# The end of a decoder step: residual and sublayer result turned to token rows before the last scaling and addition

## The edit

The last normalization is done per token row. The sums of squares are computed as columns: `acc` and the last squares are the stationary operand and two columns of ones the moving one, so that token `p` of row tile `t` has its sum on partition `p` of column pair `t`. `rstd` is a column per row tile. ScalarE multiplies `oT` by the gain in place, tile by tile, after it has squared it. TensorE transposes the residual and the scaled result, both, into separate PSUM banks; ScalarE copies the turned residual to `y_out`, and VectorE forms `turned result * rstd column + y_out` from PSUM in one instruction of 512 columns, which also is the eviction. The store waits for VectorE alone.

```diff
--- before.py
+++ after.py
@@ -360,6 +360,29 @@
             if g >= 2:
                 act.wait_ge(sq_used, g - 1 + START)
             return nc.scalar.activation(squares(n, k) if len(src.shape) == 2 else chunks(squares(n, k)), src, ACT.Square).then_inc(sq_ready, 1)
+
+        TOKENS = [(slice(P * t, min(P * t + P, T)), min(P, T - P * t)) for t in range(NT + 1)]
+
+        def rstd_columns_scalar(act, n):
+            nc.scalar.preload_act_table_set("natural_log_exp_and_others")
+            sum_ready(act, n)
+            parts = (PS[:, 0, 0:2 * NT], lnv[:, 0:2 * NT], rstd[:, 0:2 * NT]), (PS[0:NS, 0, 2 * NT:2 * NT + 2], lnv[0:NS, 2 * NT:2 * NT + 2], rstd[0:NS, 2 * NT:2 * NT + 2])
+            for sums, ln, _ in parts:
+                ins = nc.scalar.activation(ln, sums, ACT.Ln, bias=EPS_C[0:ln.shape[0], :], scale=1.0 / D)
+            ins.then_inc(ln_ready, 1)
+            act.wait_ge(ln_ready, n + START)
+            for _, ln, out in parts:
+                ins = nc.scalar.activation(out, ln, ACT.Exp, scale=-0.5)
+            ins.then_inc(rstd_ready, 1)
+
+        def sum_columns_tensor(pe, n):
+            pe.wait_ge(sq_used, KT * n - 1 + START)
+            pe.wait_ge(psum_free[0], plan["end"][0] + START)
+            pe.wait_ge(sq_ready, KT * n + START)
+            for t, (cols, w) in enumerate(TOKENS):
+                nc.tensor.matmul(PS[0:w, 0, 2 * t:2 * t + 2], acc[:, cols], ones[:, 0:2], start=True, stop=False, skip_group_check=True)
+                mm = nc.tensor.matmul(PS[0:w, 0, 2 * t:2 * t + 2], squares(n, KT - 1)[:, cols], ones[:, 0:2], start=False, stop=True, skip_group_check=True)
+            mm.then_inc(sq_used, 1)
 
         def rstd_scalar(act, n):
             nc.scalar.preload_act_table_set("natural_log_exp_and_others")
@@ -801,7 +824,9 @@
             for j in range(KT):
                 act.wait_ge(psum_free[j % 2], (k0, k1)[j % 2] + 1 + 8 + j // 2 + 1 + START)
                 square_scalar(act, n, j, oT[:, j, :])
-            rstd_scalar(act, n)
+                if l == 1:
+                    nc.scalar.activation(oT[:, j, :], oT[:, j, :], ACT.Identity, scale=gains[:, n, j:j + 1]).then_inc(y_term, 1)
+            (rstd_columns_scalar if l == 1 else rstd_scalar)(act, n)
 
         HID_EARLY = 5
 
@@ -3274,66 +3299,54 @@
         ys_out = at("s", "ys_out", [NS, D], 0)
         y_full, y_free = [sem("y_full0"), sem("y_full1")], [sem("y_free0"), sem("y_free1")]
         y_stored = sem("y_stored")
-
         y_term, y_made = sem("y_term"), sem("y_made")
-        Y_PARTS = (slice(0, TP // 2), slice(TP // 2, T))
-
-        def y_part(t):
-
-            return 0 if t < NT // 2 else 1
-
-        y_free_last = sem("y_free_last")
-
-        def y_copied(half, t):
-
-            return (y_free_last, t - NT // 2 + 1) if half == 1 and t >= NT // 2 else (y_free[half], t + 1)
-
-        def y_freed(eng, half, t):
-            s, count = y_copied(half, t)
-            eng.wait_ge(s, count + START)
-
-        def y_vector(dve):
-
-            dve.wait_ge(rstd_ready, 8 + START)
-            dve.wait_ge(x_again, 32 + VEC_BEFORE)
-            for p, cols in enumerate(Y_PARTS):
-                for k in range(KT + 1):
-                    q = KT * p + k
-                    if k < KT:
-                        if q >= 2:
-                            dve.wait_ge(y_made, q - 1 + START)
-                        nc.vector.scalar_tensor_tensor(hf[:, q % 2, cols], oT[:, k, cols], gains[:, 7, k:k + 1], rstd[:, cols],
-                                                       ALU.mult, ALU.mult).then_inc(y_term, 1)
-                    if k >= 1:
-                        dve.wait_ge(y_term, q + START)
-                        nc.vector.tensor_tensor(xT[:, k - 1, cols], xT[:, k - 1, cols], hf[:, (q - 1) % 2, cols], ALU.add).then_inc(y_made, 1)
+
+        def y_bank(t, x, half):
+
+            return 4 * ((t + 1) % 2) + 2 * x + half
 
         def y_tensor(pe):
-            pe.wait_ge(ln_ready, 7 + START)
-            for t in range(NT + 1):
-                pe.wait_ge(y_made, KT * (y_part(t) + 1) + START)
+            pe.wait_ge(x_again, 32 + VEC_BEFORE)
+            pe.wait_ge(psum_free[1], plan["end"][1] + START)
+            for t, (cols, w) in enumerate(TOKENS):
+                if t == 1:
+                    pe.wait_ge(ln_ready, 7 + START)
                 for half in range(2):
                     if t >= 2:
-                        y_freed(pe, half, t - 2)
-                    n = P if t < NT else NS
+                        pe.wait_ge(y_free[half], t - 1 + START)
                     for k in range(4):
-                        mm = nc.tensor.transpose(PS[0:n, 2 * (t % 2) + half, P * k:P * k + P], xT[:, 4 * half + k, P * t:P * t + n], ident[:, :])
+                        mm = nc.tensor.transpose(PS[0:w, y_bank(t, 1, half), P * k:P * k + P], xT[:, 4 * half + k, cols], ident[:, :])
                     mm.then_inc(y_full[half], 1)
-
-        def y_copy(eng, halves, copy, ts):
-
+                if t == 0:
+                    pe.wait_ge(y_term, KT + START)
+                for half in range(2):
+                    for k in range(4):
+                        mm = nc.tensor.transpose(PS[0:w, y_bank(t, 0, half), P * k:P * k + P], oT[:, 4 * half + k, cols], ident[:, :])
+                    mm.then_inc(y_full[half], 1)
+
+        def y_place(t, half):
+            n = slice(512 * half, 512 * half + 512)
+            return y_out[:, t, n] if t < NT else ys_out[:, n]
+
+        def y_scalar(act, ts):
             for t in ts:
-                for half in halves(t):
-                    eng.wait_ge(y_full[half], t + 1 + START)
-                    if t < NT:
-                        copy(y_out[:, t, 512 * half:512 * half + 512], PS[:, 2 * (t % 2) + half, :]).then_inc(y_copied(half, t)[0], 1)
-                    else:
-                        copy(ys_out[:, 512 * half:512 * half + 512], PS[0:NS, 2 * (t % 2) + half, :]).then_inc(y_copied(half, t)[0], 1)
+                for half in range(2):
+                    act.wait_ge(y_full[half], 2 * t + 1 + START)
+                    nc.scalar.copy(y_place(t, half), PS[0:TOKENS[t][1], y_bank(t, 1, half), :]).then_inc(y_made, 1)
+
+        def y_vector(dve):
+            dve.wait_ge(rstd_ready, 8 + START)
+            for t, (_, w) in enumerate(TOKENS):
+                for half in range(2):
+                    dve.wait_ge(y_full[half], 2 * t + 2 + START)
+                    dve.wait_ge(y_made, 2 * t + half + 1 + START)
+                    nc.vector.scalar_tensor_tensor(y_place(t, half), PS[0:w, y_bank(t, 0, half), :], rstd[0:w, 2 * t:2 * t + 1],
+                                                   y_place(t, half), ALU.mult, ALU.add).then_inc(y_free[half], 1)
 
         def y_sync(sp):
             for t in range(NT + 1):
                 for half in range(2):
-                    y_freed(sp, half, t)
+                    sp.wait_ge(y_free[half], t + 1 + START)
                 if t < NT:
                     sp.dma_start(io["y_prompt"][0, P * t:P * t + P, :], y_out[:, t, :]).then_inc(y_stored, 16)
                 else:
@@ -3403,7 +3416,7 @@
             gemm_tensor(pe, "out1", 4, 7)
             stats_tensor(pe, 5)
             ff_tensor(pe, 1, 6)
-            stats_tensor(pe, 7)
+            sum_columns_tensor(pe, 7)
             y_tensor(pe)
 
         @block.scalar
@@ -3425,7 +3438,7 @@
             keep_scalar(act, "out1", 5, 7)
             gain_split_scalar(act, 6, 2)
             ff_scalar(act, 1, 6, 7)
-            y_copy(act, lambda t: (0, 1) if t < NT // 2 else (0,), nc.scalar.copy, range(NT + 1))
+            y_scalar(act, range(NT + 1))
 
         @block.vector
         def _(dve):
@@ -3451,7 +3464,6 @@
             add_split_vector(dve, 5, 2, 8)
             ff_vector(dve, 1, 6, 7)
             y_vector(dve)
-            y_copy(dve, lambda t: (1,), nc.vector.tensor_copy, range(NT // 2, NT + 1))
 
 
 # ---- launch: one core; inputs and outputs as the reference has them ----
```

More of the change, by code:

```diff
@@ new lines, in y_tensor @@
+        def y_tensor(pe):
+            pe.wait_ge(x_again, 32 + VEC_BEFORE)
[4 more added lines that the diff above has]
+                for half in range(2):
+                    if t >= 2:
+                        pe.wait_ge(y_free[half], t - 1 + START)
[5 more added lines that the diff above has]
+                for half in range(2):
+                    for k in range(4):
+                        mm = nc.tensor.transpose(PS[0:w, y_bank(t, 0, half), P * k:P * k + P], oT[:, 4 * half + k, cols], ident[:, :])
+                    mm.then_inc(y_full[half], 1)
@@ L3295, in y_vector @@
+        def y_place(t, half):
+            n = slice(512 * half, 512 * half + 512)
+            return y_out[:, t, n] if t < NT else ys_out[:, n]
+        def y_scalar(act, ts):
+            for t in ts:
+                for half in range(2):
+                    act.wait_ge(y_full[half], 2 * t + 1 + START)
```

(27 more changed lines are left out.)

## The program it belongs to

```python
def rmsnorm(x, g):
    x32 = x.astype(jnp.float32)
    y = x32 * lax.rsqrt(jnp.mean(x32 * x32, axis=-1, keepdims=True) + EPS)
    return (y * g.astype(jnp.float32)).astype(x.dtype)

def swiglu(h, w_gate, w_up, w_down):
    return (jax.nn.silu(h @ w_gate) * (h @ w_up)) @ w_down
...
    for l in range(DEPTH):
...
        x = x + rmsnorm(out, norm_g[l, 1])
        h = rmsnorm(x, norm_g[l, 2])
        x = x + rmsnorm(swiglu(h, ffn_w_gate[l], ffn_w_up[l], ffn_w_down[l]), norm_g[l, 3])
    return x, even_new, odd_new
```

## Where the time went without the edit

| what | value |
|---|---|
| time, median of 3 runs | 3332.51 us (3328.19 to 3335.88) |
| the profiled execution: time, span | 3329.75 us, 3328.0 us |
| TensorE busy | 3085.7 us (93%) |
| VectorE busy | 1642.3 us (49%) |
| ScalarE busy | 899.4 us (27%) |
| GpSimd busy | 1458.6 us (44%) |
| mean granted TensorE clock | 0.959 of full speed |
| last matmul of the down projection begins | 3286.47 us |

### One profiled run, no edit

One profiled execution on the slowest core, in us unless ns is written; L12 is line 12 of the kernel. 1 busy time (PEld: TensorE's weight loads), 2 busy tenths in 40 slices (PEclk: granted clock), 3 DMA queues, 4 the chain that ended last, 5 costly groups with the idle time before them and its releaser, 6 DMA issues.

```text
span 3328.0 us, 71372 instructions
## 1 busy us (share of the span) xinstructions
PE 3085.7 (93%) x31308; PEld 2879.3 (87%) x31308; DVE 1642.3 (49%) x2091; ACT 899.4 (27%) x1496; POOL 1458.6 (44%) x1103
## 2 busy tenths in 40 slices
PE   7999988889999999979999798888878999999997
PEld 6989856879999999969999677766768899999996
DVE  5023174138666621354022356788822776664125
ACT  4132254232111111134111345444422311111112
POOL 3333310226777733611333346565533387774321
PEclk8999998899999999988999789999979999999998
DMA  3443553222333242113323212221151223323311
GB/s 99 126 130 106 156 164 88 92 93 64 85 88 104 77 173 88 51 64 137 119 89 106 69 48 88 55 66 47 32 179 63 77 83 86 112 77 131 137 42 61
DMA packets 342463, 312.12 MB, mean 94 GB/s; under 512 B 35335, under 2 KB 303059, under 8 KB 341020
## 3 DMA queue, kind: packets, MB, share of 16 engines
q1 hardware_dynamic: 325706, 275.99, 27.3%
q10 hardware_dynamic: 16466, 31.83, 2.5%
HBM read 212.79 MB, written 94.62 MB: 92 GB/s over the span
## 4 chain that ended last, share of the span: by engine, by line
PE 39%; DVE 7%; issue 4%; ACT 3%; POOL 2%; DMA 0%; ACTq 0%; DVEq 0%; POOLq 0%; SPq 0%
PE PS L521 17%; PE PS L688 12%; PE PS L2776 2%; PE PS L2781 2%; PE PS L2374 1%; PE PS L2843 1%; PE PS L702 1%; DVE act_lo L2508 1%; PE PS L2793 1%; DVE f_B L3240 1%; ACT i_nc L3051 1%; PE PS L2932 1%; POOL f_kk L2718 1%; ACT g_N L3053 0%; PE PS L2772 0%
## 5 line engine op out<-in xcount | busy, mean ns | idle before, releaser
L521 PE MATMUL PS<-act_hi,w_hi 128*128 128x344 f32 x1992 | 640.8, 322 | 42.3 <-DVE act_lo L2147 25.7
L521 PE MATMUL PS<-act_lo,w_hi 128*128 128x344 f32 x1992 | 637.6, 320 | 0.0
L521 PE MATMUL PS<-act_hi,w_lo 128*128 128x344 f32 x1992 | 637.1, 320 | 0.0
L502 POOL CAST w_hi<-w_raw 128x1024 fp32r<-128x1024 f32 (+1 forms) x118 | 126.3, 1070 | 1098.2 <-PE PS L521 579.4
L521 PEld LDWEIGHTS PS<-act_hi,w_hi 128*128 128x128 f32 x1992 | 376.3, 189 | 47.4 <-issue 35.2
L521 PEld LDWEIGHTS PS<-act_lo,w_hi 128*128 128x128 f32 x1992 | 376.3, 189 | 0.0
L521 PEld LDWEIGHTS PS<-act_hi,w_lo 128*128 128x128 f32 x1992 | 376.2, 189 | 0.0
L688 PE MATMUL PS<-T,wq_S 128*128 128x258 f32 x2880 | 365.7, 283 | 0.0
L688 PE MATMUL PS<-act_hi,wq_A 128*128 128x258 f32 x1920 | 364.5, 282 | 0.0
L688 PEld LDWEIGHTS PS<-T,wq_S 128*128 128x128 f32 x2880 | 354.4, 189 | 0.0
L688 PEld LDWEIGHTS PS<-act_hi,wq_A 128*128 128x128 f32 x1920 | 305.4, 190 | 0.0
(11 more groups left out here) (594 smaller groups left out, 6005.7 us busy)
## 6 DMA issues: line engine op xcount, KB each, us to landing
hidd<-hid_out SPq DMA_DIRECT2D x44, 516.0 KB, 3.4
w_raw<-in_ffn_w_gate_dram SPq DMA_DIRECT2D x44, 512.0 KB, 4.8
w_raw<-in_ffn_w_up_dram SPq DMA_DIRECT2D x44, 512.0 KB, 6.0
w_raw<-in_ffn_w_down_dram SPq DMA_DIRECT2D x32, 512.0 KB, 4.2
hid_in<-hidd SPq DMA_DIRECT2D x28, 516.0 KB, 7.3
proj<-stage ACTq DMA_DIRECT2D x24, 516.0 KB, 2.7
xT<-xkeep SPq DMA_DIRECT2D x3, 4128.0 KB, 20.3
rw<-z_st SPq DMA_DIRECT2D x24, 516.0 KB, 2.7
```

The lines of the kernel that those rows point to most:

```text
L502: nc.gpsimd.tensor_copy(w_hi[:, u, 0:kts, :], w_raw[:, u, 0:kts, :]).then_inc(w_hi_done, 1)
L521: mm = nc.tensor.matmul(PS[:, 3 * u + c, 0:CH], w[:, u, kt, :], x[:, kt, CH * c:CH * c + CH], start=(kt == 0 and part == 0), stop=(kt == k ...
```

## On the chip

The edit hardly moved the run time (-0.32%).

| | before | after |
|---|---|---|
| median of 7 runs | 3335.88 us (3328.19 to 3339.82) | 3320.51 us (3311.62 to 3327.25) |
| ratio after to before | | 0.9968, 95% interval 0.9954 to 0.9982 |
| span of the profiled execution | 3328.0 us | 3317.9 us |
| tail: end of the last sum of squares to the end of the span | 38.8 us | 27.9 us |

The kernel is faster by 0.32% (0.18 to 0.46%), 10.7 us by the ratio; the medians lie 15.4 us apart. The executions of one kernel spread over 12 to 16 us, about as much as the gain or more, so what follows is read from the tail alone, in which the traces differ by 38.8 - 27.9 = 10.9 us. The spans differ by 10.1 us; the last sum of squares came 0.8 us later after (3290.01 against 3289.21 us), ahead of the change.

A forecast was written before the change was run, and what follows sets the result against it. Bound: a serial, unoverlapped tail of 38.8 us behind the last products. Sums, first turns, eight tiles, last eviction and store end at 3312.7, 15 us less; 2 us off for the clock leaves 13 us: 3319.5 us, range 3313 to 3328.

The forecast's parts named there:

- The step on the pace of the row tiles: Turns behind the sums: eight tiles at 1.75 us each, PE a little above DVE's 1.5 us, ending at 3308.8.
- The step on the column sums: After the last sum of squares: eighteen two-column matmuls take about the 3.8 us of the twelve before, to 3293.0.
- The term that failed: PE clock in the tail: thin column matmuls may bring one half-clock stretch; 2 us taken off the gain for it.
- The rest of its sum: Tail without clock allowance: sums to 3293.0, first turns to 3294.8, eight tiles to 3308.8, eviction 0.8, store 3.1: 3312.7 us.
- The way to no gain: Tail: turns all at half clock, 27 us plus small ones, column matmuls double; near 3334 us; no chance of its own.

## Afterwards

### Why the prediction was right, and which term was too small

The forecast was 3319.5 us, faster; the median came to 3320.51 us. Direction and mechanism held, one term was mis-sized. That the two times lie within 1.0 us is luck in part: the forecast took 13 us off 3332.51 us, the median of the three runs then known. Seven runs put the median before at 3335.88 us, 15.4 us above the one after; by the ratio the gain is 10.7 us (0.32%), and between the two profiles the tail (from the end of the last sum of squares to the end of the span) fell by 10.9 us.

**The main cause.** Before, VectorE stood alone in the chain for 22.0 us with sixteen pairs of scale and add, in SBUF, while TensorE and ScalarE had to wait for each half. After, scaling and addition are done in the instruction that takes the turned tile out of PSUM, and VectorE is hidden behind TensorE. With nothing but the pairs left out of the old kernel its tail fell from 38.8 to 23.2 us. The old chain with 22.0 us less accounts for that to 0.1 us once three things are added: 1.7 us for a lower clock in the sums, 2.8 us because all 72 turns now stand in the chain, and 1.8 us more between the last copy and the end, where the stores had piled up. The change also takes Ln and Exp out of the chain (2.2 us; they shrank from 1.1 us each to 0.4 and 0.3 us and run beside the first turns).

**What was given back.** TensorE has 13.5 us more in the chain: the turns 18.1 instead of 7.0 us, the sums 6.2 instead of 3.8 us. -22.0 - 2.2 + 11.1 + 2.4 - 0.1 is -10.9 us to rounding, as measured. The 11.1 us of turns are their number, 140 in the chain instead of 40 at 0.109 us each (10.9 us), and not the clock: the old kernel's last turns also began at half clock, 4.8 us long, and lost some 2.4 us by it, the new one's some 2.6 us.

**The step on the pace of the row tiles** said 1.75 us for each tile of 128 tokens, TensorE just above VectorE. It was 1.75 us, eight turns 0.87 us, VectorE idle 0.34 us in each tile. With the residual's turns left out the tile took 1.32 us and TensorE waited for VectorE, which shows that the turns bind. VectorE's 1.5 us was a little high (1.41 us for a pair of evictions, 1.32 us where they followed each other).

**The step on the column sums** priced the eighteen two-column matmuls like the wide ones before, 3.8 us at full clock. With TensorE kept at work by extra matmuls until they began, they ran at 2.4 GHz for all but their end and took 3.85 us. That the price fitted is luck in part: the prediction likened eighteen matmuls to twelve, which were six with two records each. What the traces show is that a matmul of two columns takes 0.22 us at full clock, the same as one of 128 columns behind the same 128x128 weight load. At half clock it took 0.43 us, but with the 8-column weight load of the last tile it held the chain for 0.13 us or less, so the weight load makes the price.

**The term that failed is the clock: 2 us were taken off, it cost about 4.9.** At full clock the sums take about 3.85 us (the run with TensorE kept at work), the turns 15.5 us (the run with 128 columns of ones in the column sums, where the clock was back before the turns) and the end 3.7 us, 23.0 us; measured were 27.9 us. Of the difference 2.4 us were lost in the sums and 2.6 us in the first three groups of eight turns, 1.90, 1.71 and 1.71 us instead of 0.87. The prediction allowed for one slow stretch and took 2 us for it; the stretch lasted 10.2 us, in two profiles of two. The rest of its sum was 0.5 us too long (23.5 us for the tail), which hid part of this: with the 2 us its tail was 25.5 us, 2.4 us short of the 27.9 us measured.

**What goes with the slow stretch.** Two things, each shown by a few profiles only. TensorE stands idle for 2.5 us ahead of the sums; the clock fell 1.1 to 2 us into them in six of seven profiles with that gap, with wide matmuls as with thin ones (in the old kernel's profile it fell only later, after TensorE had gone idle again). How long it stayed down differed with what followed: 3.4 us with 128 or 344 moving columns in the sums (one profile each of the changed kernel with either, and one of the old kernel without its pairs), 6.8, 10.2 and 10.2 us with two columns. With the gap filled by wide matmuls it fell nonetheless, 3.1 us into the two-column matmuls; only 0.7 us of them was left, and it stayed down for 3.4 us. With the two-column matmuls widened to 128 columns the tail was 2.7 us shorter in the one run taken, and the sums took about as long (6.1 against 6.2 us, though with 3.4 instead of 4.9 us of them at half clock). What the profiles do not settle is why the clock falls at these points and why the length differs among runs of two columns.

The Trainium skill, in "TensorE: Matmul & The Clock Gate" ("What's actually happening"), says that the slow clock is the default and activity releases it, at a point that varies from run to run. The traces agree: 1.00 came back only behind turns or wide matmuls, 5.3, 5.8, 3.5 and 2.7 us into the turns in the four profiles with two-column sums. The same page ("Part 4: PE-mode transpose") says, beside times for bfloat16, that the full clock does not engage for transposes. Here, with float32 turns, it did: in the changed kernel the clock rose from 0.50 to 1.00 while TensorE did nothing but turns, and stayed there for 12.8 us of them at 109 ns each. By that sentence the 144 turns would have cost about 31 us, an estimate from the 0.21 us of one turn in the slow groups, and the gain would have been lost; the measurement decides against it.

**The way to no gain** that the prediction named, half clock in all the turns and sums twice as long, came true only for the first 24 turns or so and for most of the sums. Its own terms add up to a tail of 41.9 us, 3.1 us more than before, so nearer 3336 us than the 3334 us it gave.

### What to carry to other kernels

A scaling that is one factor per partition in the layout of the output can go into the instruction that evicts the turned tile; doing it there turned 22 us of VectorE in the chain into turns of TensorE at half that price, even though twice as much is turned. Before replacing a wide matmul with a thin one, price it by its weight load, and look at the granted clock of what comes behind: 2 columns cost the same 0.22 us as 128, and the clock stayed down for up to 10.2 us with them. After such a change, read what waits for what in one period: here TensorE binds at 1.75 us with VectorE at 1.41 close behind, so halving the turns gained only 0.4 us a tile. In the two runs whose stores stood closer together 1.8 and 1.9 us more passed at the end than in the kernels they were made from.

### What the runs showed of the hardware that was not expected

- In the run in which TensorE never stood idle ahead of the sums, its clock fell from 1.00 to 0.50 behind 3.1 us of two-column matmuls with their weight loads, with TensorE recorded as busy all the time.
- A float32 matmul with a 128x128 weight load (two records) takes 0.22 us at 2.4 GHz and 0.43 us at 1.2 GHz, with 2 moving columns as with 128.
- The last tile of 8 tokens costs TensorE as much as one of 128: eight turns with an 8-column weight load take 0.87 us, and the two groups take 1.75 us for 32 KB of output:

```profile
3312.65 0.85 PEld L3318 LDWEIGHTS PS<-ident,xT 128*8 128x8 f32 x8
3312.76 1.04 PE L3318 MATMUL PS<-ident,xT 128*8 128x128 f32 x8
```
